# A transformer block on eight cores: key and value projections with tokens as weights, and the own-token projections without the token ahead

### What does this kernel compute?

```python
proj = hn @ w_in                                   # hn: (256, 2048), RMS-normed
q, k, v, p_rwkv, gates = split(proj)
xs = p_rwkv + mu * (token_shift(p_rwkv) - p_rwkv)  # token_shift: the row of the token before
r, k, v, xw, xa, xg = split(xs)                    # r, k, v: 1024 wide each, xg: 256 wide
kk = (k * k_k) / max(norm_per_head(k * k_k), 1e-12)
g = sigmoid(xg) @ g2
y = wkv7_scan(r, decay, k, v, -kk, kk * a)         # chunked here, 64 tokens in a chunk
h = x + (sig(g_att) * (attention @ w_att_o) + sig(g_rwkv) * (y_normed_gated @ w_rwkv_o)) @ w_mix_out
h = h + cross_attention(...)
h = h + swiglu(...)
```

### What was edited?

Keys and values: four panels form a group of 512 columns, and slot j of a group takes a quarter of each of its four panels. The tokens (two tiles of 128) are now the weights, and 512 columns of keys or values pass over them; the result, tokens by columns, is copied out by ACT and transposed by PE back to columns by tokens. The side work of DVE and ACT is cut into smaller pieces and put at other quarters; v2, v3 and all of the unit keys come after the last quarter. Square root and reciprocal become Ln and Exp on ACT for the norms of keys, and of queries and keys of the attention.

Own tokens: xg and r are computed with the 64 own tokens as weights, and 512 (xg: 256) columns pass over them. The one token ahead is left out of these products: its row is accumulated from the same panels as products by partition, on DVE for xg and the first half of r, on ACT (scaling) and POOL (adding) for the second half of r, and PE sums over partitions against ones. A slot is free once both are done with it. Fillers ahead of steps are fewer, and part of gates moves ahead of g2.

```diff
-FILLS |= {"fv0": 3, "fv1": 3, "fv2": 3, "fv3": 3, "o": 4, "nrk": 1}
+FILLS |= {"fv0": 2, "fv1": 2, "fv2": 2, "fv3": 2, "o": 1, "nrk": 1}
 for _l in range(1, LEVELS):
-    FILLS |= {f"{n}_{_l}": 1 for n in ("x0", "x1", "x2", "x3", "z0", "z1", "z2", "z3")}
+    FILLS |= {f"{n}_{_l}": 1 for n in ("x0", "x1", "x2", "x3", "z0", "z2")}
...
+                if i in SPLIT:
+
+                    g, j = divmod(SPLIT.index(i), GROUP)
+                    four = a["panels"][SPLIT[GROUP * g]:SPLIT[GROUP * g] + GROUP]
+                    src = four[:, :, j * QW:(j + 1) * QW].rearrange("n p w -> p n w")
+                    sp.dma_start(split(slot(i), GROUP), src).then_inc(panel_full[SLOT[i]], 16)
+                    continue
+                if i in PREV:
+
+                    n = 2 if i in AT_PANEL["xg"] else 4
+                    g, j = divmod(AT_PANEL["r"].index(i), 4) if n == 4 else (0, AT_PANEL["xg"].index(i))
+                    i0 = AT_PANEL["r"][4 * g] if n == 4 else AT_PANEL["xg"][0]
+                    src = a["panels"][i0:i0 + n][:, :, j * PW // n:(j + 1) * PW // n].rearrange("n p w -> p n w")
+                    sp.dma_start(split(slot(i), n), src).then_inc(panel_full[SLOT[i]], 16)
...
+            acc = own_last["r1"]
+            for k in range(1, KD):
+                pool.wait_ge(s["prev_scaled"], k + 1)
+                if k > 1:
+                    pool.wait_ge(s["prev_added"], k - 1)
+                pool.tensor_tensor(acc, scaled[0] if k == 1 else acc, scaled[k % 2], ADD).then_inc(s["prev_added"], 1)
...
+            def four_tiles(g, j, b):
+                m = GROUP * g + j
+                at.n += 1
+                for t in range(QUARTERS):
+                    k = QUARTERS * j + t
+                    if t < QUARTERS - 1:
+                        pe.wait_ge(s["w_lo"], (QUARTERS - 1) * m + t + 1)
+                    else:
+                        pe.wait_ge(s["w_lo_pool"], m + 1)
+                    if g == 0:
+                        pe.wait_ge(s["xlo_ready"], k + 1)
+                    for n in range(2):
+                        x_hi, x_lo = (x[:, k, n * P:(n + 1) * P] for x in (xhi, xlo))
+                        mm(b[n][:, :], x_hi, whi[:, t, :], start=k == 0, stop=False)
+                        mm(b[n][:, :], x_lo, whi[:, t, :], start=False, stop=False)
+                        last = mm(b[n][:, :], x_hi, wlo[:, t, :], start=False, stop=k == KD - 1)
+                    last.then_inc(s["panel_used"] if t == QUARTERS - 1 else s["quarter_used"], 1)
...
+            def turn_tiles(g):
+                for j in range(2):
+                    b = use(f"{'kkvv'[g]}{g % 2 * 2 + j}")
+                    for n in range(2):
+                        pe.wait_ge(s["kv_raw_out"], 2 * g + n + 1)
+                        for i in range(2):
+                            last = tr(b[:, i * S + n * P:i * S + (n + 1) * P], by_tokens[:, n, (2 * j + i) * P:(2 * j + i + 1) * P],
+                                      ident)
+                    last.then_inc(s["kv_turned"], 1)
...
-            def shifted_own(names, panels):
-                per = panels // len(names)
-                for j in range(panels):
-                    if j % per == 0:
-                        b = use(names[j // per])
-                    w = take()
-                    for k in range(KD):
-                        last = mm(b[:, j % per * (CH + 1):(j % per + 1) * (CH + 1)], w[:, k * P:(k + 1) * P], with_last(k),
-                                  start=k == 0, stop=k == KD - 1)
-                        if k == KD - 1:
-                            last.then_inc(s["panel_used"], 1)
-                        if k % 4 == 3:
-                            yield
+            def gate_lora_in():
+                b = use("xg_raw0")
+                for k in range(KD):
+                    if k % GW == 0:
+                        take()
+                    last = mm(b[halves[k % 2], 0:2 * P], mine(k), two_wide(at.n - 1)[:, k % GW, :, :], start=k < 2,
+                              stop=k >= KD - 2)
+                    if k % GW == GW - 1:
+                        last.then_inc(s["panel_used"], 1)
+                    if k % 4 == 3:
+                        yield
+            def last_sums(name, accs, n):
+                b = begin(name)
+                pe.wait_ge(s["prev_part"], n)
+                if name == "r_prev":
+                    pe.wait_ge(s["prev_added"], KD - 1)
+                for i, acc in enumerate(accs):
+                    for q in halves:
+                        last = mm(b[q, i:i + 1], acc[:, q], ones[:, 0:1], start=True, stop=True)
+                last.then_inc(s["work_done"], 1)
...
-            fillers = [shifted_own(["xg"], 2), shifted_own(["r0", "r1"], PAIRS), gate_lora(), narrow("gates", mine),
+            fillers = [gate_lora_in(), narrow("r", mine, turn_before=("xg", 0), turn_last=False),
+                       narrow("gates", mine, turn_before=("r", 1), turn_last=False, chunks=(0, 1)), gate_lora(),
+                       narrow("gates", mine, chunks=range(2, 8)),
...
+            def kv_raw(g, n):
+                if g:
+                    act.wait_ge(s["kv_turned"], 2 * g)
+                act.wait_ge(s["panel_used"], SPLIT[GROUP * g + GROUP - 1] + 1)
+                copy(by_tokens[:, n, :], bank(f"kv_raw{g}_{n}")[:, :]).then_inc(s["kv_raw_out"], 1)
+                act.wait_ge(s["kv_raw_out"], 2 * g + n + 1)
+                act.sem_inc(bank_read(f"kv_raw{g}_{n}"), 1)
...
-                go(A4, A4, ACT.Sqrt).then_inc(s["kk_root"], 1)
-
-            def decay_before():
-
-                act.wait_ge(s["lex_ready"], 1)
-                go(A1, A1, ACT.Exp, scale=-DECAY)
-                go(pinc[:, :, :], A2[:, :, OWN:S], ACT.Exp, scale=-DECAY)
-                own.link(go(pend[:, :, :], A2[:, :, CH - 1::CH], ACT.Exp, scale=-DECAY))
-
-            def decay_inverse():
-                go(A2, A2, ACT.Exp, scale=DECAY).then_inc(s["decays"], 1)
+                own.link(go(A4, A4, ACT.Ln))
+                for n in range(2):
+                    at = slice(4 * n, 4 * n + 4)
+                    go(A4[:, at, :], A4[:, at, :], ACT.Exp, scale=-0.5).then_inc(s["kk_root"], 1)
...
-            go(aqk, aqk, ACT.Sqrt).then_inc(s["qk_root"], 1)
+            own.link(go(aqk, aqk, ACT.Ln))
+            go(aqk, aqk, ACT.Exp, scale=-0.5).then_inc(s["qk_root"], 1)
...
+            def scale_last(n):
+                for k in range(scales.n, scales.n + n):
+                    i = AT_PANEL["r"][4 + k // KW]
+                    if k % KW == 0:
+                        act.wait_ge(panel_full[SLOT[i]], 16 * LOADS[i])
+                    if k >= 2:
+                        act.wait_ge(s["prev_added"], max(k - 2, 1))
+                    go(split(scaled[k % 2], 4), four_wide(i)[:, k % KW, :, :], ACT.Copy, scale=hn[:, k, OWN - 1:OWN])\
+                        .then_inc(s["prev_scaled"], 1)
+                scales.n += n
...
             def unit_key(p):
 
-                dve.wait_ge(s["kk_root"], 1)
-                link(v_.reciprocal(A4[:, p, :], A4[:, p, :]))
+                dve.wait_ge(s["kk_root"], p // 4 + 1)
                 link(v_.scalar_tensor_tensor(A4[:, p, :], k_[:, p, :], pcol("k_k", p), A4[:, p, :], MUL, MUL))
...
+                pair = PAIR_AT.get(q)
+                if pair:
+                    two_pairs(kT if pair[0] == "k" else vT, int(pair[1]), pair)
+                pair = PAIR_AT.get(q - 1)
+                if pair and pair[0] == "k":
+                    shift(kT, 2 * int(pair[1]), 2, S, lambda p: pcol("mu_k", p), s["k_mixed"])
+                elif pair:
+                    shift(vT, 2 * int(pair[1]), 2, S, lambda p: pcol("mu_v", p), s["v_mixed"], v_tmp)
...
+            two_pairs(vT, 2, "v2")
+            two_pairs(vT, 3, "v3")
+            shifted_values(2)
+            for p in range(PAIRS):
                 unit_key(p)
...
+            steps = [(name, n, k) for name, n in (("xg", 2), ("r0", 4)) for k in range(KD)]
+            done_steps = Taken()
+            def last_token(n):
+                for name, tiles, k in steps[done_steps.n:done_steps.n + n]:
+                    kw = GW if tiles == 2 else KW
+                    i = PREV[(0, 2, 6)[("xg", "r0", "r1").index(name)] + k // kw]
+                    w = (two_wide if tiles == 2 else four_wide)(i)[:, k % kw, :, :]
+                    acc = split(own_last[name], tiles)
+                    if k % kw == 0:
+                        dve.wait_ge(panel_full[SLOT[i]], 16 * LOADS[i])
+                    h_k = hn[:, k, OWN - 1:OWN]
+                    if k:
+                        ins = v_.scalar_tensor_tensor(acc, w, h_k, acc, MUL, ADD)
+                    else:
+                        ins = v_.tensor_scalar(acc, w, h_k, None, MUL)
+                    if k % kw == kw - 1:
+                        ins.then_inc(s["prev_part"], 1)
+                        dve.wait_ge(s["prev_part"], PREV.index(i) + 1)
+                    else:
```

(126 more changed lines are left out.)

147 lines of the change are left out of this document (82 added, 65 removed).

### What did one profiled run look like?

One profiled execution on the slowest core, in us unless ns is written; L12 is line 12 of the kernel. 1 busy time (PEld: TensorE's weight loads), 2 busy tenths in 40 slices (PEclk: granted clock), 3 DMA queues, 4 the chain that ended last, 5 costly groups with the idle time before them and its releaser, 6 DMA issues.

```text
span 844.2 us, 15120 instructions; the slowest of 8 cores (836.6 to 844.2 us)
## 1 busy us (share of the span) xinstructions
PE 724.8 (86%) x6814; PEld 448.3 (53%) x6814; DVE 255.5 (30%) x364; ACT 166.4 (20%) x271; POOL 48.8 (6%) x46
## 2 busy tenths in 40 slices
PE   4998989999999999999999999996766666666665
PEld 3888989779975555664465776432222122122111
DVE  3759677975322332113620242200000000000000
ACT  4374472021321211112200111210000000000000
POOL 0335413000000000000000000000000000000000
PEclk9999999999999999999999999999999999999999
DMA  8944444996578998899999999999999999999995
GB/s 275 340 159 150 160 152 158 290 331 241 181 235 264 314 341 299 281 341 341 342 346 338 334 342 343 344 336 337 338 346 341 330 344 341 346 324 346 344 346 187
DMA packets 34928, 250.07 MB, mean 296 GB/s; under 512 B 3952, under 2 KB 4080, under 8 KB 5040
## 3 DMA queue, kind: packets, MB, share of 16 engines
q1 hardware_dynamic: 34272, 246.14, 86.0%
q0 software_dynamic: 448, 2.88, 1.0%
q10 hardware_dynamic: 144, 0.08, 0.1%
HBM read 248.83 MB, written 0.26 MB: 295 GB/s over the span
## 4 chain that ended last, share of the span: by engine, by line
PE 58%; DMA 33%; DVE 6%; ACT 2%; issue 1%; SPq 0%; POOL 0%; DVEq 0%; ACTq 0%
PE st L467 21%; DMA ring<-in_panels 17%; PE st L439 7%; PE mb L496 7%; PE st L570 5%; DMA vT<-in_panels 4%; DMA ring<-in_out_panels 4%; DMA MTT<-in_panels 4%; DMA vecs<-in_out_panels 4%; PE st L805 3%; PE st L528 2%; PE st L529 2%; PE st L530 2%; PE st L450 2%; DVE wlo L1216 1%; PE mb L646 1%
## 5 line engine op out<-in xcount | busy, mean ns | idle before, releaser
L467 PE MATMUL st<-ring,vecs 128*64 128x512 f32 x336 | 80.5, 604 | 31.4 <-DMA ring<-in_panels 30.9
L528 PE MATMUL st<-xhi,whi 128*128 128x256 f32 x256 | 75.8, 296 | 7.9 <-DVE wlo L1216 5.7
L1541 DVE TENSOR_TENSOR chain<-st,vecs 128x256 f32<-128x256 f32 x11 | 4.7, 425 | 235.7 <-ACT vecs L1162 235.7
L529 PE MATMUL st<-xlo,whi 128*128 128x256 f32 x256 | 73.9, 289 | 0.0
L530 PE MATMUL st<-xhi,wlo 128*128 128x256 f32 x256 | 73.9, 289 | 0.0
L467 PE MATMUL st<-ring,hn 128*64 128x512 f32 x272 | 67.5, 607 | 0.0
L467 PEld LDWEIGHTS st<-ring,vecs 128*64 128x64 f32 x336 | 22.0, 136 | 79.1 <-issue 42.5
L439 PE MATMUL st<-hn,ring 128*128 128x256 f32 (+1 forms) x288 | 52.9, 346 | 11.2 <-DMA ring<-in_panels 11.2
L439 PEld LDWEIGHTS st<-hn,ring 128*128 128x128 f32 x288 | 46.2, 197 | 18.3 <-DMA ring<-in_panels 11.2
L528 PEld LDWEIGHTS st<-xhi,whi 128*128 128x128 f32 x256 | 50.4, 197 | 10.0 <-DVE wlo L1216 6.4
L876 ACT ACTIVATE by_tokens<-st,rs 128x512 f32<-128x512 f32 x23 | 15.8, 687 | 200.5 <-PE st L467 200.5
(11 more groups left out here) (328 smaller groups left out, 949.7 us busy)
## 6 DMA issues: line engine op xcount, KB each, us to landing
ring<-in_panels SPq DMA_DIRECT2D x133, 1024.0 KB, 15.4
vecs<-in_panels SPq DMA_DIRECT2D x25, 1024.0 KB, 25.5
MTT<-in_panels SPq DMA_DIRECT2D x14, 1024.0 KB, 30.8
kT<-in_panels SPq DMA_DIRECT2D x11, 1024.0 KB, 23.1
vT<-in_panels SPq DMA_DIRECT2D x11, 1024.0 KB, 22.0
hn<-in_panels SPq DMA_DIRECT2D x10, 1024.0 KB, 32.8
ring<-in_out_panels SPq DMA_DIRECT2D x7, 1024.0 KB, 34.0
gates<-in_panels SPq DMA_DIRECT2D x6, 1024.0 KB, 33.6
```

The costliest lines, as they stand in the source:

```text
L467: last = mm(b[halves[k % 2], :], tokens(k), w[:, k % KW * NC:(k % KW + 1) * NC], start=k < 2, stop=k >= kd - 2)
L528: mm(dst, w_hi, xhi[:, k, :], start=k == 0, stop=False)
L529: mm(dst, w_hi, xlo[:, k, :], start=False, stop=False)
```

### What were the times without the change?

| what | value |
|---|---|
| median of 3 executions | 854.79 us (852.77 to 866.42) |
| profiled execution, its own time | 846.32 us |
| its span, on the slowest core | 844.2 us |
| spans of the 8 cores | 836.6 to 844.2 us |
| mean granted TensorE clock of the cores | 0.991 to 0.998 |
| PE busy | 724.8 us (86%) |
| PE weight loads | 448.3 us (53%) |
| DVE busy | 255.5 us (30%) |
| ACT busy | 166.4 us (20%) |
| POOL busy | 48.8 us (6%) |
| DMA | 250.07 MB, mean 296 GB/s |

### Faster or slower?

Run time went down by 0.72%.

| what | before | after |
|---|---|---|
| median of 7 executions | 855.26 us (852.77 to 916.78) | 848.75 us (846.07 to 896.98) |
| ratio, 95% interval | | 0.9928 (0.9903 to 0.9952) |
| profiled execution, its own time | 846.32 us | 846.07 us |
| its span, slowest core | 844.2 us | 844.3 us |
| spans of the 8 cores | 836.6 to 844.2 us | 830.4 to 844.3 us |

The account below looks back on a forecast made before the run. PE was taken to set the pace up to about 350 us, and DMA, coupled through the ring, later. From 854.8 us, minus 9 (keys and values), minus 17 (own tokens), plus 2 (token ahead): about 831 us, range 812 to 848.

Parts of the forecast that it names:

- Keys and values: Key and value stage, about 118 us: wider products gain PE 5 us, shorter side work 4 more; 9 us saved.
- Own tokens: xg and r: 38.6 us of records become 17 to 20, turning back costs 1.5; about 17 us leave the path.
- the token ahead: 32 DVE steps, some 22 us, beside a path of PE pieces: mostly hidden, at a cost of 2 us.
- What bounds the kernel: Whole kernel: PE sets the pace where the change acts, DMA is the limit later, with the ring as coupling.
- the change of weights: Key and value products: it sets the 0.12 us of a float32r product with 256 columns; 768 are 92 us.
- time saved before 350 us: Before about 350 us: saved time moves every later transfer forward and arrives at the end nearly whole.
- The way to the other side: Scan, xg and r: DVE held, PE waits some 15 us, DMA never catches up; about 860 us, no separate chance.

### Why was the prediction wrong?

The main cause of the outcome: the weight products for the one token ahead of the own 64, which the change takes from PE and gives to DVE, ACT and POOL, cost 16.5 us. With all of that work left out the changed kernel runs at 0.9735 of the time before (0.9707 to 0.9762), with it at 0.9928 (0.9903 to 0.9952), and 0.0193 of 855 us are 16.5 us, known to about 3 us. What PE saves by passing 512 columns over 64 tokens is nearly all lost again while PE waits for three other engines.

Below, the end of the scan is the start of the normalisation behind it, as the median of the 8 cores of one profiled execution.

The prediction was 831 us, in a range from 812 to 848; measured were 848.75, so also the range missed, by 0.75 us. The runs measured each part of the sum: keys and values gave 5 us (forecast 9), the own tokens 17.7 (forecast 17), the token ahead cost 16.5 (forecast 2), and 855.3 - 5 - 17.7 + 16.5 are 849.1. Point by point:

- What bounds the kernel. It said that PE sets the pace up to about 350 us, and that DMA, coupled through the ring of slots, sets the rest. This held for the kernel before, where PE has no idle time from 150 to 250 us, and from 400 to 600 us the DMA share is 0.99 to 1.00 in all kernels. Yet DMA was already at 0.90 to 0.98 between 150 and 170 us in the kernel before, and a kernel that comes to this stretch earlier waits there, as the next point shows.
- Keys and values, 9 us forecast. The stage ends at 134.4 us instead of 145.1, 10.7 us. The gain from wider products was smaller than said: one of 512 columns takes 0.227 us and not 0.218 (384 are 87 us, not 84), nearly twice the 0.12 us of one with 256, so the change of weights, to which the prediction put the 0.12 us, left little to save. PE's idle time in the stage fell from 7.9 to 3.0 us, where the prediction took 15 us for waits and 4 of them as gained; and its granted clock, 0.97 on average before (0.93 from 75 to 125 us), is 1.00, which the prediction had no term for. But time saved before 350 us, which was to arrive at the end nearly whole, did not do so here. With keys and values alone changed the stage ends 9.9 us earlier, 0.9 us of new transposes and 2.1 us of PE waiting for a transfer leave 6.9 us at the first product of the scan and 6.6 at its end, and the kernel measures 0.9942 (0.9860 to 1.0024): 5 us, with an interval that also holds none and 12.
- Own tokens, 17 us forecast. With the work for the token ahead left out, the step from keys and values alone to both is 0.9942 to 0.9735, some 17.7 us. The size was right, as far as the wide interval of the first number tells. At the end of the scan 10.7 us of it are there, with one more panel used by PE, some 3 us of transfer.
- The token ahead, the step that failed. It said: 32 steps on DVE, some 22 us, beside a path of PE pieces, mostly hidden, at a cost of 2 us. The 32 steps took 21.0 us (15 at 0.48, 15 at 0.81 us, and the first of each sum, 1.6 together), so their size was right (its own rates, 0.6 us for 16 of them and 1 us for 16, give 25.6 and not 22). Hidden they were not. Two stretches of the kernel before show how full DVE was (busy us and instructions of PE, its weight loads, DVE, ACT and POOL; then granted clock, DMA share, GB/s):

```profile
150.00:175.00 25.00, 25.00 (x177) 15.46 (x175) 24.09 (x30) 1.85 (x4) 0.00 (x0) 1.00 0.96 293
175.00:200.00 25.00, 25.00 (x391) 22.82 (x391) 18.20 (x23) 5.64 (x8) 0.00 (x0) 1.00 0.99 341
```

From 175 us on DVE does the merges, norms and masks between PE's steps, and the new steps stand between these in one fixed order; in the changed kernel PE waits 5.1 us for DVE there. Leaving out DVE's share gave 8.5 us at the end of the scan and 0.0073 in the time, some 6 us. The prediction set the DVE steps against PE's pieces and did not ask what DVE has to do in that stretch and who waits for it.

- The other half of the token ahead, ACT and POOL, got no term at all, and no reason for that. POOL's 15 additions take 1.34 us each, 20 us together, ACT's scalings wait for them, ACT's copies for PE stand behind the scalings, and PE waits 4.1 us for one of them. Leaving this share out gave 10.9 us at the end of the scan and 0.0097 in the time, some 8 us.
- The way to the other side was named in the prediction: the token ahead holds DVE, and with it both the merges of the scan and the slots, and PE waits some 15 us. PE's idle time between 150 and 250 us did rise from 0 to 15 us. It was priced at 860 us because it was joined with losses elsewhere that did not come, and it left out ACT and POOL. With the measured 16.5 us in place of the 2 the sum gives 831 + 14.5 = 845.5 us; the rest to the measured 848.75 is that keys and values gave 4 us less than forecast. The slots are the lesser part: with the same work done, but on a constant table and with no slot held, the kernel measures 0.9905 (0.9868 to 0.9942), 3.1 us come back at the end of the scan, and PE's waits for transfers between 150 and 260 us fall from 5.3 to 1.4 us, while those for DVE and for ACT's copy stay.
- The clock, for which there was no term. Over the 8 cores PE is busy for 86.2 us of the 100 between 150 and 250 us at a granted clock of 0.93, and for 97.4 at 1.00 with the work for the token ahead left out. That is 11 us of idle time and, as an estimate from the 0.07 of the clock over 100 us, some 7 us more, near the 18.6 us at the end of the scan.

The Trainium skill has a figure for POOL's part: "GPSIMD Engine Reference", section 3.1 (Elementwise), puts an addition of two float32 tensors of 2048 elements at 1.96 times the time of DVE. This case agrees: 1.34 us on POOL for 512 elements, 0.69 us for a DVE product of the same size.

Bytes explain most of the end. By 400 us the cores had fetched 102.7 MB of 250 before, 104.0 MB after the change, 109.8 MB with the token ahead left out. The 1.3 MB gained are 3.8 us at 340 GB/s, of some 6 that the ratio 0.9928 stands for. The profiled execution of the change then ran at 337 GB/s and that of the kernel before at 340; over the last 146 MB that is 3.8 us as well, which is why the two profiled executions show no difference. This rate seems to go with the chip. The four kernels timed on one chip fetch at 337 to 339 GB/s from 400 to 600 us, and the kernel before took 850.60 to 853.28 us there; the two timed on another fetch at 340 there, and the kernel before took 844.74 to 847.81. The profiled execution of the kernel before, at 846.32 us, lies below all its 7 timed ones (852.77 and more) and fits the second group; on which chip it ran is not on record, so this stays open.

### What carries over to other kernels?

Where work is moved off the busiest engine, look at what the receiving engines do in that very stretch and who waits for it: steps put between the links of a chain that runs through several engines are not hidden by a low busy share. Here 21.0 us of them on DVE cost 8.5 us at the end of the scan, and 20 us of additions on POOL, with the scalings before them, 10.9. When the work is split and the two shares come one behind the other in the chain, their costs add up, as these two did. In a kernel whose tail is bound by DMA, count the bytes fetched before the tail begins: a saving counts only as far as it moves bytes forward.

### What did the runs show of the hardware?

The time of a float32r product with 128 x 128 weights is 0.12 us for 256 columns and 0.227 us for 512: per column it falls from 0.47 to 0.44 ns only, so longer passes gained 5 us in 92. A float32 record with 65 columns took 0.121 us, as long as the float32r one with 256; the types differ, so this doesn't show what the length of a pass costs below 256 columns.

PE's idle gaps were paid for a second time. In the changed kernel the granted clock is 0.86 between 200 and 225 us, after PE had 5.34 us of work in the 10 us before 200. A group of 32 small products, 1.08 us at full clock, took 1.81 us at 202.8 us in the kernel that does the same work without held slots, so it ran for the most part at the lower level. The 0.86 is a mean over the two levels of the clock, 2.4 and 1.2 GHz. With the work for the token ahead left out, most of PE's gaps were gone and the clock was 1.00 from 150 to 250 us. The Trainium skill says the same in "TensorE: Matmul & The Clock Gate", section "What's actually happening": an idle PE gets half the clock, and the records agree.

Fetching a panel in rows of 2 KB instead of 8 KB cost nothing measurable: 0.9928 with them, 0.9915 without, each within the other's interval. The Trainium skill's "DMA: Bandwidth & Descriptors", section Specifications, puts the least transfer for the full rate at 512 B. This case agrees as far as it goes: with rows of 2 KB and more DMA moved 318 and 327 GB/s from 160 to 180 us; no row size near 512 B was run.
